# Even heads' factors kept in exchanged order so that one product of 128 columns makes both halves of w, with attention's product in another bank, R K made in four parts, and half of y issued ahead of u1

## The chip, the cores and the metric

The program runs on all eight cores of one Trainium2 chip. Every time is device time in microseconds (us); the time of a run is that of its slowest core. A profile shows one execution on its slowest core, here core 5. PE is the TensorE matmul queue, PEld its weight loads, DVE VectorE, ACT ScalarE, POOL GpSimd, SP the queue that issues most DMAs.

## The reference, cut to what matters

The reference is a trunk of two layers over 1024 tokens of width 1024. Layer 0 has two groups of heads behind one input projection: gated linear attention (GLA, 4 heads) and RWKV-7 (8 heads of 64). Layer 1 is sliding-window attention. The change lies in layer 0. The RWKV part is this recurrence:

```python
def step(S, inp):
    r_t, w_t, k_t, v_t, a_t, b_t = inp
    sa = jnp.einsum('bhvk,bhk->bhv', S, a_t)
    S = S * w_t[:, :, None, :] + sa[..., None] * b_t[:, :, None, :] + v_t[..., None] * k_t[:, :, None, :]
    return S, jnp.einsum('bhvk,bhk->bhv', S, r_t)
...
o_b = o_b + jnp.sum(r * k * r_k.astype(f32), axis=-1, keepdims=True) * v
```

The kernel computes it in 16 chunks of 64 tokens. Inside a chunk the recurrence is a triangular system for each head; its inverse, applied to two factors, is the matrix W of the chunk. Between chunks only the state S is carried. GLA is also chunked:

```python
att = jnp.einsum('bnihd,bnjhd->bnhij', q * jnp.exp(b - ref), k * jnp.exp(ref - b))
att = jnp.where(causal, att, 0.0)
o_intra = jnp.einsum('bnhij,bnjhv->bnihv', att, v)
o_inter = jnp.einsum('bnihd,nbhdv->bnihv', q * jnp.exp(b), S_prev)
```

Of layer 0 every core keeps the state over all tokens and produces outputs only for its last 256 columns (the tail, 4 chunks).

## The kernel before, in words

Stages follow each other in blocks, each ended by a barrier of all engines: project0, invert_chunks (L863), run_chunks (L1185 on), mix_and_out_project, and layer 1. Within a block each engine has its own list of instructions, written out by hand; semaphores are waited for with `after(engine, name, count)`. A wait holds back everything behind it on that engine.

**invert_chunks** takes the 16 chunks in 8 rounds (`ROUNDS`) of two chunks (`STREAMS`, index u), each with four pairs of heads (`PAIRS`, index q). A pair holds its even head in partitions 0 to 63 and its odd head in 64 to 127 (`halves()`). A float32 matmul of the program stands in the trace as two weight loads and two matmul records. The steps of a round r on PE are, in their order: `u1(r)`, `y(r)`, `u0(r+1)`, `w(r)`, `xt1(r+1)`, `turn_a(r+1)`, `a_prod(r+2)`. The helper `crossed` (L936 to L944) records u1, y, turn_a and a_prod at L943, `straight` (L929 to L934) u0 and xt1 at L934, and w has its own L995. All are products of 64 rows, 64 weight columns, and 64 or (y, a_prod) 128 moving columns.
- `xt1` (bank U) is copied by ACT, `keep_xt1` (L1104), into XT1. `turn_a` (bank Y) is copied by ACT, `keep_at` (L1110), into the second factor of L: one instruction over 128 partitions and 512 elements. The first factor of L is written by DVE, `keep_l` (L1037), one instruction of the same size that also multiplies by the mask `strict`.
- `u1` gives DVE's `join_m1` (L1049). `y` waits for keep_l and keep_at, and goes in two halves (two pairs of heads each) into banks Y and U. ACT's `keep_y` (L1118) copies each half into Y, kept as [u, q, factor, 64].
- `u0(r+1)` waits for the first of these copies. DVE's `join_m0` (L1043) takes its product, and `xt1(r+1)` waits for that.
- `w` multiplies each factor of Y with M1: 2 chunks x 4 pairs x 2 factors x 2 heads are 32 matmuls, 64 records. The output's upper or lower half is chosen by `(h + i) % 2`, h the head's parity, i the factor. ACT (L1123) and DVE (L1054) copy the banks of even and of odd heads to WS.
- DVE's order in a round is join_m1(r), keep_l(r+1), join_m0(r+1), keep_w_odd(r), set_x0(r+2). ACT's is keep_ab(r+1), keep_y(r), keep_w_even(r), keep_xt1(r+1), keep_at(r+1).

**run_chunks** steps c from -1 to 16 over the chunks. In step c PE makes `u(c)`, `state(c)` (both recorded at L1270) and the GLA work of a tail chunk g = c - 6: `turn_gla(g)` (L1364), `products_gla(g-1)` (L1374 to L1379), `turn_gla_output(g-2)` (L1388), `attend_gla(g)` (L1349, L1354), and in steps 6, 8, 10 and 11 `r_products` 0 to 3 (L1400). The last turn_gla_output, of chunk 3, stands in step 12 ahead of `state(12)`, and `project_gla` (L1412, eight matmul records of 512 columns a call) begins there. On DVE, `decay(c+1)` is L1436, `state(c)` L1444, `keep_attention` L1463, `keep_gla` L1470 to L1473, `norm_gla` L1480, `gate_gla` L1487, `keep_r_products` L1493. On ACT, `keep_u` is L1525, `stage_r` L1548, `root_gla` L1560, `keep_gla_turn` the 128x384 form of L1520.
PSUM banks: r_products and the transposed GLA outputs both use BANK_R, so turn_gla_output waits for `ar_kept` (keep_r_products) and r_products for `g_gated` (gate_gla). Attention's product uses BANK_A. BANK_G holds the turned V in columns 0 to 255 and the turned keys in 256 to 383.
POOL makes the decayed keys (L858, four instructions of 64x256 a chunk), and at the end of its list R K (L1262): one instruction over 128x1024, once `g_norm` has reached 4.

Of the kernel before, what the change touches and what calls it, by code (L numbers as in the profile page):

```python
# [25 lines left out]
P = 128  # L26
# [7 lines left out]
C = 64  # L34
# [828 lines left out]
def invert_chunks(nc, sb, sem, ctx, psum, A0, BK, XB, WS, GK, GG, small, ident, strict, masks, joint_in, G, KBG, next_tables,  # L863
# [15 lines left out]
    L = [buf(f"L{i}", (STREAMS, PAIRS, 2, C)) for i in range(2)]  # L879
# [32 lines left out]
    with nc.Block() as block:  # L912
# [15 lines left out]
        def _(pe):  # L928
# [49 lines left out]
            def y(r):  # L978

                after(pe, "l_kept", r + 1)  # L980
                after(pe, "at_kept", r + 1)
                for g, bank in enumerate((BANK_Y, BANK_U)):
                    crossed(bank, lambda u, q, rows: XT1[rows, u, q], lambda u, q, rows: L[r % 2][rows, u, q], "y_prod", 2 * C,
                            range(g * PAIRS // 2, (g + 1) * PAIRS // 2))

            def w(r):

                after(pe, "m1_kept", r + 1)
                after(pe, "y_kept", 2 * r + 2)
                for u in both:  # L990
                    for q in range(PAIRS):
                        for i in range(2):
                            for h, rows in halves():
                                out = slice((h + i) % 2 * C, ((h + i) % 2 + 1) * C)
                                last = pe.matmul(psum[out, BANK_W + h, (u * PAIRS + q) * C:(u * PAIRS + q + 1) * C],  # L995
                                                 Y[rows, u, q, 1 - i], M1[rows, u, q], start=True, stop=True)
                last.then_inc(s["w_prod"], 1)
# [6 lines left out]
            for r in range(ROUNDS):  # L1004
                u1(r)
                y(r)
                if r + 1 < ROUNDS:
                    u0(r + 1)
                w(r)
                if r + 1 < ROUNDS:  # L1010
                    xt1(r + 1)
                    turn_a(r + 1)
                if r + 2 < ROUNDS:
                    a_prod(r + 2)

        @block.vector
        def _(dve):
# [14 lines left out]
            def keep_l(r):  # L1032
# [4 lines left out]
                dve.tensor_tensor(L[r % 2][:, :, :, 0, :], by_factor(BANK_A, 0), to_each(strict), ALU.mult).then_inc(s["l_kept"], 1)  # L1037
# [55 lines left out]
        def _(act):  # L1093
# [12 lines left out]
            def keep_at(r):  # L1106
# [3 lines left out]
                act.activation(L[r % 2][:, :, :, 1, :], by_pair(BANK_Y), ACT.Copy).then_inc(s["at_kept"], 1)  # L1110
# [34 lines left out]
def run_chunks(nc, sb, sem, chain, ctx, PS, A0, RT, BK, VT, QK, GV, G, GG, WS, small, ident, upward, tables_in, SG, KBG, GS, gla_norm,  # L1145
# [49 lines left out]
    BANK_GS = (BANK_R, BANK_A)  # L1195

# [19 lines left out]
    def tail_cols(j):  # L1216

        return cols(NP + j)
# [12 lines left out]
    with nc.Block() as block:  # L1231
# [6 lines left out]
        def _(pool):  # L1238
# [23 lines left out]
            pool.tensor_tensor(RT[:], RT[:], BK[:, 0, :, T0:T], ALU.mult).then_inc(s["rk"], 1)  # L1262
            pool.wait_ge(s["rk"], 1)

        @block.tensor
        def _(pe):
# [77 lines left out]
            def attend_gla(j):  # L1344
                after(pe, "gs_set", 1)
                after(pe, "g_att_kept", j)
                for q in R2:
                    for _, rows in halves():
                        last = pe.matmul(PS[BANK_A][rows, q * C:(q + 1) * C], QK[rows, 1, q, tail_cols(j)], QK[rows, 0, q, tail_cols(j)],  # L1349
# [8 lines left out]
            def turn_gla(j):  # L1358
                after(pe, "gp_kept", TILES)
                after(pe, "g_turn_kept", j)  # L1360
                for q in R2:
# [21 lines left out]
            def turn_gla_output(j):  # L1383
                after(pe, "g_norm", j + 1)
                after(pe, "ar_kept", j + 1)
                after(pe, "g_gated", j)
                for q in R2:
                    last = pe.transpose(PS[BANK_R][:, q * P:(q + 1) * P], GO[:, q], ident[:])  # L1388
# [3 lines left out]
            def r_products(j):  # L1392
# [3 lines left out]
                after(pe, "g_gated", j)  # L1396
# [18 lines left out]
            for c in STEPS:  # L1415
# [6 lines left out]
                        (products_gla, g - 1, TAILS), (turn_gla_output, g - 2, LAST),  # L1422
                        (attend_gla, g, TAILS), (r_products, r if r != 2 else -1, TAILS),
# [3 lines left out]
        def _(dve):  # L1427
# [31 lines left out]
            def keep_attention(j):  # L1459
                after(dve, "g_att", j + 1)  # L1460
                after(dve, "g_prod", j)
                after(dve, "zeroed", 1)
                dve.copy_predicated(GA[:], upward[:].unsqueeze(1).to_broadcast([P, GP, C]).bitcast(I32),  # L1463
                                    PS[BANK_A][:, 0:GP * C].rearrange("p (q t) -> p q t", q=GP)).then_inc(s["g_att_kept"], 1)
# [18 lines left out]
            def gate_gla(j):  # L1483
# [3 lines left out]
                dve.scalar_tensor_tensor(out=sg, in0=PS[BANK_R][:, 0:GP * P].rearrange("p (q t) -> p q t", t=C),  # L1487
# [731 lines left out]
```

## Time and profile before

| what | us |
|---|---|
| runs: median, lowest, highest of 3 | 543.19, 539.06, 585.72 |
| the profiled execution | 540.31 |
| its span on core 5, the slowest | 538.5 |
| spans of the other cores | 532.7 to 538.5 |
| PE busy, PEld busy, DVE busy on core 5 | 479.8, 394.0, 351.4 |

The page gives busy times of engines, 40 slices of the span, DMA queues, the chain that ended last and the costliest groups of instructions. The last chain on the page is followed back only over the final 12 us, so what orders the work around the change has to be read from the engines' rows in order of time. In such a row stand the start, the time from the first start to the last end, engine, line, operation, tiles, shapes, count, and in brackets the idle time before it with what ended it. "issue" there is idle time that no other engine's event ended.

### The profile page before, as it was taken

To read this page: it belongs to the slowest core of one execution; us is meant where nothing else is said; L and a number is where in the kernel's file an instruction comes from. 1 tells how busy PE (TensorE), PEld (TensorE's weight loads), DVE (VectorE), ACT (ScalarE), POOL (GpSimd) and SP (SyncE) were. 2 spreads that over 40 slices of the span, in tenths; PEclk is the share of its full clock that TensorE was granted. 3 is DMA by queue.
4 is the path that set the end of the run, shared out by engine and by line. 5 is a ranking of instruction groups with operands and counts; after the bars stand their busy time and mean duration, and the time that the engine had idled before them with its cause. 6 is when DMAs were issued, how large, how long until landed. Compare 5 with 4: busy or idle time off the path is not lost. (4 is left out here: it accounts for less than half of the span.)

```text
span 538.5 us, 12712 instructions; the slowest of 8 cores (532.7 to 538.5 us)
## 1 busy us (share of the span) xinstructions
PE 479.8 (89%) x5392; PEld 394.0 (73%) x5392; DVE 351.4 (65%) x678; ACT 267.3 (50%) x483; POOL 117.3 (22%) x109
## 2 busy tenths in 40 slices
PE   0899986999999999999978878799887998999995
PEld 0799765778787778888868777677764554898983
DVE  1664748694956699999945765377764367484462
ACT  3855956777858245541134444568662242113332
POOL 1301000000002331431340000277332000724501
PEclk9899999899999999999988999899888999999998
DMA  7902121222112421112000000350000097487301
GB/s 227 305 5 43 37 78 39 79 79 51 69 39 79 118 65 45 64 68 83 1 4 4 6 4 5 119 197 4 2 2 1 1 277 269 137 237 250 121 0 41
DMA packets 11433, 43.84 MB, mean 81 GB/s; under 512 B 1936, under 2 KB 3056, under 8 KB 10864
## 3 DMA queue, kind: packets, MB, share of 16 engines
q1 hardware_dynamic: 11376, 43.02, 25.4%
q8 instruction: 43, 0.70, 0.5%
q14 instruction: 14, 0.11, 0.1%
HBM read 42.49 MB, written 0.52 MB: 80 GB/s over the span
## 5 line engine op out<-in xcount | busy, mean ns | idle before, releaser
L239 PE MATMUL ps<-HNH,WH 128*128 128x512 f32 (+2 forms) x208 | 68.3, 347 | 6.5 <-ACT VQ L570 6.5
L239 PE MATMUL ps<-HNL,WH 128*128 128x512 f32 (+2 forms) x208 | 67.1, 341 | 0.0
L230 PE MATMUL ps<-HNH,WH 128*128 128x512 f32 (+2 forms) x176 | 62.5, 355 | 0.0
L230 PE MATMUL ps<-HNH,WL 128*128 128x512 f32 (+2 forms) x176 | 61.3, 348 | 0.0
L230 PE MATMUL ps<-HNL,WH 128*128 128x512 f32 (+2 forms) x176 | 61.2, 348 | 0.0
L858 POOL TENSOR_TENSOR KBG<-BK,G 64x256 f32<-64x256 f32 x60 | 37.2, 639 | 85.3 <-PE ps L1309 84.2
L239 PEld LDWEIGHTS ps<-HNH,WH 128*128 128x128 f32 x208 | 39.9, 192 | 16.1 <-issue 10.9
L239 PEld LDWEIGHTS ps<-HNL,WH 128*128 128x128 f32 x208 | 39.9, 192 | 4.3
L242 PE MATMUL ps<-HNH,WL 128*128 128x512 f32 (+2 forms) x208 | 40.2, 336 | 0.0
L230 PEld LDWEIGHTS ps<-HNH,WH 128*128 128x128 f32 x176 | 33.8, 192 | 5.9 <-issue 2.0
L230 PEld LDWEIGHTS ps<-HNL,WH 128*128 128x128 f32 x176 | 33.8, 192 | 4.1
L230 PEld LDWEIGHTS ps<-HNH,WL 128*128 128x128 f32 x176 | 33.8, 192 | 3.9
L242 PEld LDWEIGHTS ps<-HNH,WL 128*128 128x128 f32 x208 | 32.9, 189 | 4.1
L366 POOL TENSOR_TENSOR WL<-WR,WH 128x1024 fp32r<-128x1024 f32 x8 | 20.3, 2540 | 44.8 <-PE ps L230 38.9
L366 POOL TENSOR_TENSOR WL<-SG,WH 128x1024 fp32r<-128x1024 f32 x1 | 2.4, 2383 | 120.6 <-PE ps L230 120.6
L1525 ACT ACTIVATE VSU<-ps 64x256 f32<-64x256 f32 x32 | 12.1, 378 | 29.5 <-PE ps L1270 29.0
L568 ACT ACTIVATE RAW<-ps,par 128x512 f32<-128x512 f32 (+1 forms) x22 | 14.2, 646 | 24.4 <-PE ps L230 24.4
L384 PE MATMUL ps<-ident,BK 128*128 128x128 f32 x64 | 10.9, 324 | 15.8 <-DVE BK L676 15.4
L1444 DVE TENSOR_TENSOR VSU<-VQ,ps 64x256 f32<-64x256 f32 x30 | 12.5, 417 | 18.5 <-PE ps L1270 18.2
L823 DVE TENSOR_TENSOR VQ<-VQ 128x480 f32<-128x480 f32 (+14 forms) x30 | 23.8, 793 | 1.0
L1828 POOL CAST WO1H<-BK 128x1024 fp32r<-128x1024 f32 x8 | 8.5, 1062 | 70.9 <-POOLq L1596 53.5
L366 POOL TENSOR_TENSOR WL<-RAW,WH 128x1024 fp32r<-128x1024 f32 x6 | 15.2, 2529 | 34.9 <-PE ps L230 25.0
(313 smaller groups left out, 1133.8 us busy)
## 6 DMA issues: line engine op xcount, KB each, us to landing
WR<-in_w0t SPq DMA_DIRECT2D x15, 512.0 KB, 4.0
GV<-in_w1t SPq DMA_DIRECT2D x10, 512.0 KB, 5.3
BK<-in_x SPq DMA_DIRECT2D x8, 512.0 KB, 12.1
A<-in_w0t SPq DMA_DIRECT2D x8, 512.0 KB, 4.6
WO<-in_wout SPq DMA_DIRECT2D x1, 4096.0 KB, 17.2
BK<-in_wout SPq DMA_DIRECT2D x1, 4096.0 KB, 22.5
W1B<-in_w1t SPq DMA_DIRECT2D x8, 512.0 KB, 5.1
RAW<-in_w0t SPq DMA_DIRECT2D x6, 512.0 KB, 3.8
```

The costliest lines, as they stand in the source:

```text
L230: last = pe.matmul(out, a, b, start=(k == 0 and i == 0), stop=(k == n - 1 and i == 2))
L239: pe.matmul(out, ah, b, start=(k == 0 and i == 0), stop=False)
L242: last = pe.matmul(out, lows(k)[0], highs(k)[1], start=False, stop=(k == n - 1))
L366: ins = pool.tensor_tensor(WL[:, n % 2], landing(n), WH[:, n % 3].bitcast(F), ALU.subtract)
L384: last = pe.transpose(PS[4 + g % 4][:, j * P:(j + 1) * P], XR[:, 2 * i + j, k * P:(k + 1) * P], ident[:])
L568: act.activation(RAW[:, n % 2, c0 + 1:c0 + 1 + width], bank[:, 0:width], ACT.Copy, scale=mu)
L823: link(dve.tensor_tensor(step[:, :, :, 0:r], step[:, :, :, 0:r], x[:, :, :, r:r + 1].to_broadcast([P, 2, NC, r]), ALU.mult))
L858: last = pool.tensor_tensor(KBG[d % 2][rows, :, at_half, :], BK[rows, i, :, cols(d)], G[rows, :, d:d + 1].to_broadcast([C, PAIRS, C]), ALU ...
L1444: ins = dve.tensor_tensor(of_parity(VS[(c + 1) % 2][rows], e), SD[rows], by_pair(BANK_S, rows), ALU.add)
L1525: ins = act.activation(of_parity(VU[c % 2][rows], e), by_pair(BANK_U, rows), ACT.Copy)
L1828: pool.tensor_copy(high[:, k, :], raw[:, k, :]).then_inc(wo1_split, 1)
```

## The change

Three edits in invert_chunks: L gets the layout [pair, 4 slots, 64] in which both factors of a chunk lie side by side, the even heads' two factors in exchanged order. keep_l and keep_at then write different slots for the upper and the lower partitions, in two instructions of 64 partitions each. w becomes one matmul per chunk, pair and head with 128 weight columns. y is called in two halves, the first ahead of u1.

Three edits in run_chunks: attention's product moves to columns 384 to 511 of BANK_G (with waits that keep it apart from the copy and the writes of the other columns), and the turned outputs to the second half of the first 512 columns of BANK_A. turn_gla_output no longer waits for ar_kept, r_products no longer for g_gated, and r_products 0, 1 and 3 stand ahead of attend_gla in a step. R K is made in four instructions of 128x256.

```diff
-    L = [buf(f"L{i}", (STREAMS, PAIRS, 2, C)) for i in range(2)]
+    L = [buf(f"L{i}", (PAIRS, 2 * STREAMS, C)) for i in range(2)]
+    inner, outer = slice(1, 3), slice(0, 4, 3)
+    upper, lower = (rows for _, rows in halves())
+    slots = (((upper, inner), (lower, outer)), ((upper, outer), (lower, inner)))
...
-            def y(r):
+            def y(r, g):
 
                 after(pe, "l_kept", r + 1)
+                after(pe, "xt1_kept", r + 1)
                 after(pe, "at_kept", r + 1)
-                for g, bank in enumerate((BANK_Y, BANK_U)):
-                    crossed(bank, lambda u, q, rows: XT1[rows, u, q], lambda u, q, rows: L[r % 2][rows, u, q], "y_prod", 2 * C,
-                            range(g * PAIRS // 2, (g + 1) * PAIRS // 2))
+                crossed((BANK_Y, BANK_U)[g], lambda u, q, rows: XT1[rows, u, q], lambda u, q, rows: L[r % 2][rows, q, 2 * u:2 * u + 2], "y_prod", 2 * C,
+                        range(g * PAIRS // 2, (g + 1) * PAIRS // 2))
...
-                        for i in range(2):
-                            for h, rows in halves():
-                                out = slice((h + i) % 2 * C, ((h + i) % 2 + 1) * C)
-                                last = pe.matmul(psum[out, BANK_W + h, (u * PAIRS + q) * C:(u * PAIRS + q + 1) * C],
-                                                 Y[rows, u, q, 1 - i], M1[rows, u, q], start=True, stop=True)
+                        for h, rows in halves():
+                            last = pe.matmul(psum[:, BANK_W + h, (u * PAIRS + q) * C:(u * PAIRS + q + 1) * C],
+                                             Y[rows, u, q].rearrange("p k t -> p (k t)"), M1[rows, u, q], start=True, stop=True)
...
             for r in range(ROUNDS):
+                y(r, 0)
                 u1(r)
-                y(r)
+                y(r, 1)
...
-                dve.tensor_tensor(L[r % 2][:, :, :, 0, :], by_factor(BANK_A, 0), to_each(strict), ALU.mult).then_inc(s["l_kept"], 1)
+                for rows, at in slots[0]:
+                    ins = dve.tensor_tensor(L[r % 2][rows, :, at, :], by_factor(BANK_A, 0)[rows].rearrange("p u q t -> p q u t"),
+                                            strict[rows].unsqueeze(1).unsqueeze(1).to_broadcast([C, PAIRS, STREAMS, C]), ALU.mult)
+                ins.then_inc(s["l_kept"], 1)
...
-                act.activation(L[r % 2][:, :, :, 1, :], by_pair(BANK_Y), ACT.Copy).then_inc(s["at_kept"], 1)
+                for rows, at in slots[1]:
+                    ins = act.activation(L[r % 2][rows, :, at, :], by_pair(BANK_Y)[rows].rearrange("p u q t -> p q u t"), ACT.Copy)
+                ins.then_inc(s["at_kept"], 1)
...
+    ATT = slice(GP * (P + C), GP * (P + 2 * C))
...
-            pool.tensor_tensor(RT[:], RT[:], BK[:, 0, :, T0:T], ALU.mult).then_inc(s["rk"], 1)
-            pool.wait_ge(s["rk"], 1)
+            for q in R4:
+                pool.tensor_tensor(RT[:, q], RT[:, q], BK[:, 0, q, T0:T], ALU.mult).then_inc(s["rk"], 1)
+            pool.wait_ge(s["rk"], PAIRS)
...
-                        last = pe.matmul(PS[BANK_A][rows, q * C:(q + 1) * C], QK[rows, 1, q, tail_cols(j)], QK[rows, 0, q, tail_cols(j)],
+                        last = pe.matmul(PS[BANK_G][rows, ATT][:, q * C:(q + 1) * C], QK[rows, 1, q, tail_cols(j)], QK[rows, 0, q, tail_cols(j)],
...
             def turn_gla(j):
                 after(pe, "gp_kept", TILES)
                 after(pe, "g_turn_kept", j)
+                after(pe, "g_att_kept", j)
...
             def turn_gla_output(j):
                 after(pe, "g_norm", j + 1)
-                after(pe, "ar_kept", j + 1)
                 after(pe, "g_gated", j)
                 for q in R2:
-                    last = pe.transpose(PS[BANK_R][:, q * P:(q + 1) * P], GO[:, q], ident[:])
+                    last = pe.transpose(PS[BANK_A][:, (GP + q) * P:(GP + q + 1) * P], GO[:, q], ident[:])
...
             def r_products(j):
                 after(pe, "staged_r", j + 1)
                 after(pe, "gs_set", 1)
                 after(pe, "ar_kept", j)
-                after(pe, "g_gated", j)
...
-                        (products_gla, g - 1, TAILS), (turn_gla_output, g - 2, LAST),
-                        (attend_gla, g, TAILS), (r_products, r if r != 2 else -1, TAILS),
+                        (products_gla, g - 1, TAILS), (turn_gla_output, g - 2, LAST), (r_products, r if r != 2 else -1, TAILS),
+                        (attend_gla, g, TAILS),
...
             def keep_attention(j):
                 after(dve, "g_att", j + 1)
+                after(dve, "g_turn_kept", j + 1)
```

keep_attention then reads columns 384 to 511 of BANK_G, and gate_gla reads the turned outputs from BANK_A.

## Rows read from the trace of the kernel before

**Rows 1.** Spans and granted TensorE clock by core.
```profile
core 4: 532.7 us, clock 0.982
core 5: 538.5 us, clock 0.972
```

**Rows 2.** Core 5 by stretches: busy of PE, PEld, DVE, ACT, POOL; clock; DMA.
```profile
384.00:388.00 4.00, 3.72 (x55) 3.64 (x56) 2.21 (x6) 1.68 (x7) 0.00 (x0) 0.62 0.02 6
398.00:402.00 4.00, 3.69 (x34) 3.11 (x36) 1.77 (x5) 1.89 (x5) 0.18 (x1) 0.58 0.01 4
408.00:412.00 4.00, 3.81 (x21) 2.06 (x22) 2.25 (x6) 0.00 (x0) 0.00 (x0) 0.61 0.00 0
```

**Rows 3.** One round of invert_chunks on core 5 in order of time.
```profile
305.78 1.01 PEld L934 LDWEIGHTS ps<-M0I,X0I 64*64 64x64 f32 x32
...
307.77 0.26 PEld L943 LDWEIGHTS ps<-ident,A 64*64 64x64 f32 x11 [0.64 <-issue]
...
308.29 0.60 ACT L1110 ACTIVATE L1I<-ps 128x512 f32<-128x512 f32 x1 [0.71 <-PE ps L943]
...
309.30 0.90 PEld L943 LDWEIGHTS ps<-L1I,XT1I 64*64 64x64 f32 x31
...
309.62 0.74 DVE L1049 COPY_PREDICATED M1I<-MK,ps 128x512 f32<-128x512 int32 x1 [0.33 <-PE ps L943]
310.06 1.08 ACT L1118 ACTIVATE YI<-ps 128x512 f32<-128x512 f32 x2 [0.31 <-PE ps L943]
310.26 0.67 DVE L1037 TENSOR_TENSOR L0I<-ps,MK 128x512 f32<-128x512 f32 x1
...
311.86 0.54 PEld L934 LDWEIGHTS ps<-XT0I,AB0I 64*64 64x64 f32 x16 [0.51 <-issue]
...
312.27 1.07 PEld L995 LDWEIGHTS ps<-M1I,YI 64*64 64x64 f32 x64
...
312.59 0.74 DVE L1043 COPY_PREDICATED M0I<-MK,ps 128x512 f32<-128x512 int32 x1 [1.65 <-PE ps L934]
313.38 1.01 PEld L934 LDWEIGHTS ps<-M0I,X0I 64*64 64x64 f32 x32
```

**Rows 4.** DMA queues from 277 to 345 us: packets, MB, share.
```profile
q8 instruction: 15, 0.25, 1.6%
```

**Rows 5.** Weight loads of 128 columns, core 5: layer 1 and project0.
```profile
503.05 0.97 PEld L1901 LDWEIGHTS ps<-V,PT 128*128 128x128 f32 x8
...
78.31 0.31 PEld L440 LDWEIGHTS ps<-GV,SG 32*128 32x128 f32 x8 [0.35 <-issue]
```

**Rows 6.** ACT copy of 64 partitions and 512 elements, core 5.
```profile
401.45 0.59 ACT L1537 ACTIVATE VSU<-ps 64x512 f32<-64x512 f32 x1
```

**Rows 7.** run_chunks on core 5 in order of time, steps 7 to 13.
```profile
376.95 1.26 DVE L1436 TENSOR_TENSOR VQ<-VSU,G 64x256 f32<-64x256 f32 x2
...
384.28 1.43 PE L1400 MATMUL ps<-WS,BK 128*64 128x64 f32 x32 [1.21 <-DVE SG L1487]
...
397.51 0.69 DVE L1493 TENSOR_TENSOR WS<-ps,upward 128x512 f32<-128x512 f32 x1
...
398.31 0.41 PE L1388 MATMUL ps<-ident,KTOK 128*128 128x128 f32 x2 [2.15 <-issue]
...
404.47 2.89 DVE L1436 TENSOR_TENSOR VQ<-VSU,G 64x256 f32<-64x256 f32 x2
404.71 2.37 POOL L1262 TENSOR_TENSOR RT<-RT,BK 128x1024 f32<-128x1024 f32 x1 [0.45 <-DVE KTOK L1480]
...
407.40 0.69 DVE L1493 TENSOR_TENSOR WS<-ps,upward 128x512 f32<-128x512 f32 x1
408.19 0.41 PE L1388 MATMUL ps<-ident,KTOK 128*128 128x128 f32 x2 [3.19 <-issue]
...
409.33 5.15 PE L1412 MATMUL ps<-WO,SG 128*128 128x512 f32 x8
...
417.60 3.70 PE L1412 MATMUL ps<-WO,SG 128*128 128x512 f32 x8
```

More of the change, by code:

```diff
@@ L1463, in keep_attention @@
                 dve.copy_predicated(GA[:], upward[:].unsqueeze(1).to_broadcast([P, GP, C]).bitcast(I32),
-                                    PS[BANK_A][:, 0:GP * C].rearrange("p (q t) -> p q t", q=GP)).then_inc(s["g_att_kept"], 1)
+                                    PS[BANK_G][:, ATT].rearrange("p (q t) -> p q t", q=GP)).then_inc(s["g_att_kept"], 1)
             def keep_gla(j):
@@ L1486, in gate_gla @@
                 sg = SG[:, 0:4, cols(j)]
-                dve.scalar_tensor_tensor(out=sg, in0=PS[BANK_R][:, 0:GP * P].rearrange("p (q t) -> p q t", t=C),
+                dve.scalar_tensor_tensor(out=sg, in0=PS[BANK_A][:, GP * P:2 * GP * P].rearrange("p (q t) -> p q t", t=C),
                                          scalar=gla_norm, in1=sg, op0=ALU.mult, op1=ALU.mult).then_inc(s["g_gated"], 1)
```

## The prediction

> **What bounds the kernel now.** I read the spans of the cores first: the slowest have 538.5 us, the fastest 532.7 [rows 1]. In the stretches of core 5 the clock falls to 0.58 to 0.62 three times in run_chunks, each time behind idle time of PE [rows 2]. Then I read both stages in order of time, where each wait shows.
>
> In invert_chunks a round takes 7.60 us, from one xt1 to the next (305.78 to 313.38) [rows 3]. The chain is: xt1, ACT's copy, turn_a, keep_at (ends 308.89), y, keep_y, u0, join_m0 (ends 313.33), xt1. PE's own queue fits equally tight: w's loads run from 312.27 to 313.34. Two gaps in this chain are ended by no other engine: 0.64 in turn_a and 0.51 in u0. In every round they stand three records earlier, 256 instructions apart (a round has 256 loads, 256 matmuls and 6 separate waits). The instruction queue moved 15 packets, 0.25 MB, in 68 us: some 16.5 KB each, one per 256 instructions of PE [rows 4]. Gap end to gap end is 4.09 us here (307.77 to 311.86) and the round of about two such blocks takes 7.60, so I read 3.8 us as the least time for 256 instructions: **fetching is a bound beside the chain.**
>
> In run_chunks PE stands before three steps that wait for a shared bank: 1.21 at r_products 1 (for gate_gla), 2.15 at turn_gla_output of chunk 2 (for keep_r_products, ended 398.20) and 3.19 at that of chunk 3 (for keep_r_products at 407.40) [rows 7]. The last is late because the second instruction of decay (L1436) ran beside POOL's R K: 2.89 for two, done 0.28 after POOL, against 1.26 beside the short instructions that make decayed keys [rows 7].
>
> **The change, part by part.**
>
> *w.* Its 32 matmuls become 16 of 128 weight columns. Now 64 loads take 1.07, or 17 ns apiece, in four tiles of the array: 67 ns from load to load in one tile [rows 3]. Eight loads of 128 columns take 0.97 on the full array, 0.11 to 0.12 apiece with the overlap of the last [rows 5]. Whether two tiles of 64 rows load at the same time no row of w shows; four tiles of 32 rows do, eight loads in 0.31 [rows 5]. So 16 loads in each of two tiles: 16 x 0.11 = 1.8, 0.7 more than now. Bounds: 32 x 0.017 = 0.5 if only the count mattered, 32 x 0.11 = 3.5 if the tiles load in turn. I take 1.8, by the row with the same width.
>
> *keep_l and keep_at.* Each becomes two instructions of 64 partitions with 512 elements. ACT's of that shape takes 0.59 [rows 6], as long as one over 128 partitions (0.60); DVE's 0.67 will hardly differ (bounds 0.34 and 0.67 apiece). So +0.60 for keep_at, +0.67 for keep_l.
>
> *y ahead of u1.* The first half no longer stands behind u1 (0.5), the second still does, and u1 now stands behind half of y (0.4) and so behind keep_at. join_m1 gets later by that and takes keep_l and join_m0, queued behind it on DVE, with it. ACT's keep_ab, the DMAs and POOL are passed by nothing.
>
> *The round anew*, from xt1 at 0, with the gaps taken out: keep_xt1 ends at 1.80, keep_at (two) at 3.02, first half of y 3.15 to 3.55, u1 to 4.05 (product there at 4.30), join_m1 to 5.10, keep_l (two) to 6.45, join_m0 to 7.20, xt1 at 7.25. On PE: keep_y's first copy ends at 4.4, u0 4.55 to 5.5, w 5.5 to 7.3. Both end together, as now. The same working for the kernel before gives 6.1 without the gaps, 1.5 below what it takes; the gaps of the two blocks fill this.
> Fetching: 518 instructions a round become some 457 (64 fewer, about 3 waits more): 457/256 x 3.8 = 6.8. It is below 7.3, so the gaps should go but for a little where the list is densest (turn_a to the second half of y: 256 instructions in 3.6). Round: 7.35, or 0.25 to 0.3 less. Seven of them: -2.1. The last round has no fetch limit to win back: +0.6 keep_at, about +0.3 u1, +0.7 w: +1.6. **invert_chunks: -0.5.** Bounds: the round at 6.8 gives -4, at 8.5 +8.
>
> *r_products 1.* Its 1.21 goes; it starts as turn_gla_output ends. But attend_gla, now behind its 1.0, makes keep_gla_turn, then stage_r and keep_u later on ACT, so of 1.2 I keep 0.7. In step 6, where no wait was, the same order puts these 1.0 ahead of the same copies and costs, by my estimate, 0.4. r_products 2 waits for nothing now: 0. The other new waits (turn_gla and keep_attention) are for copies done well before: 0, up to +0.5 where ACT is late.
>
> *turn_gla_output 2.* It stands ready at the end of products_gla; 2.15 of idle goes [rows 7], and u(11) is next in PE's list, held then only by state(10)'s sum, which DVE makes two steps ahead of keep_r_products. Of 2.15 I take -2.0, bounds -1.0 to -2.3.
>
> *Chunk 3 and R K in parts.* turn_gla_output 3 no longer waits. The next to be late is project_gla, which still waits for keep_r_products and gate_gla. With parts of 0.6 (2.37/4) the decay waits for one part, as beside the decayed keys (also 0.6 each), 1.26 instead of 2.89 for two [rows 7]. That is 1.6 earlier. state(12) also leaves PE ahead of it, 0.3. -1.9, bounds -0.6 (DVE gets no turn between parts) to -2.4.
> Sum of run_chunks: -0.7 + 0.4 - 2.0 - 1.9 = **-4.2**.
>
> *Clock.* The eight records of project_gla take 5.15 behind the long idle time and 3.70 later [rows 7]: 1.45 for one stretch at 1.2 instead of 2.4 GHz. The other two [rows 2] take 4 x 0.4 = 1.6 of PE's work at most; where other engines bound the steps less, I take 1.2 each. Cores without them are up to 5.8 shorter [rows 1]. If all three go: -3.8; if none, 0. The slowest of eight cores counts, and short idle times (1.3 before project_gla) remain: I give back 1.0.
>
> **Sum:** 540.3 - 0.5 - 4.2 - 3.8 + 1.0 = 532.8, **533 us**. 540.3 is the profiled execution (span 538.5, 1.8 around it); the median of the runs is 2.9 higher.
>
> **The rivals.**
> - *The gaps are no fetch limit and stay.* "Runtime: NRT & Kernel Launch" of the Trainium skill, section "Instruction fetch mechanics", says that fetching is hidden, since the sequencer dispatches slower than the memory is filled. By that rule the trace disagrees, as the gaps stand every 256 instructions. Without a fetch limit, what now adds 1.5 to a round's chain would stay with it: 7.3 + 1.3 = 8.6, +7 over seven rounds, 540. For it speaks only that the gaps are uneven (none to 1.2).
> - *Fetching is the only bound* and my chain is too long (w at its lower bound, DVE at 0.34): 6.8 a round, 529. Against it: the row of ACT's 64 partitions.
> - *The clock stays low.* PE still idles in steps 11 and 12, and one of eight cores keeps two or three stretches: 536.
> - *Slower: w's two tiles load in turn.* w takes 3.5 and ends PE's list of the round at 9.1: +1.5 in seven rounds, +3.4 in the last, 14 in all, 547. It decides once a round is beyond 8.7, where it eats the 8 of run_chunks. Against it: four tiles load together [rows 5].
> - *The edits in run_chunks do nothing* since another wait follows each at once: 540. Against it: operands of all three steps are ready by the rows.
>
> **How the numbers follow.** Forecast 0.52; clock stays 0.17; gaps stay 0.11; fetch the only bound 0.10; run_chunks does nothing 0.05; slower 0.05. Range 527 to 540: it leaves out the slower case and the edges. A measurement here tells about 2% from no change. 2% is 529.5 by the profiled time and 532.3 by the median; the fetch case and the lower side of the forecast reach there: faster 0.25, within 2% 0.71, slower 0.04.
>
> **What would show it.** w's loads: 32 of 128 columns, over 1.8. keep_at and keep_l: two of 0.6 to 0.67. Rounds of 7.3 to 7.4 with gaps under 0.3. No idle PE ahead of L1388 in steps 10 and 12; R K in four of 0.6 and decay(12) at 1.3; project_gla some 6 earlier in its stage on core 5, its first eight records in 3.7. Clock above 0.9 at the three places. Wrong: a round over 7.7, or a low clock in the same places on most cores.

## The result and the profile after

The kernel with the change takes 534.77 us in the median of seven runs (lowest 533.64), the kernel before, run in turn with it, 542.18 (lowest 539.06). The ratio is 0.9888 with a 95% interval of 0.9859 to 0.9917: 1.1% faster, within the 2%. 533 was forecast. Both lists hold one or two runs well above the rest, in which some cores ran at a lower mean clock; the medians count them, the ratio leaves them out. The profiled execution of after took 535.0.

The spans of the cores of after (span and mean granted clock; the fastest, the slowest, and core 5, which the rows of before show in [rows 1]):

```profile
core 5: 533.1 us, clock 0.980
core 7: 529.5 us, clock 0.988
```

The gain is not spread over the stages as forecast. For each core of both profiles I took three stretches: invert_chunks from the first set_x0 to the first transpose of run_chunks, run_chunks from there to mix's first matmul, and what comes after. "Last" is the time from the start of the last join_m0 to the first transpose of run_chunks. Means over the eight cores, in us, with lowest and highest core:

| | before | after | difference |
|---|---|---|---|
| project0 and what else is ahead | 279.2 | 277.8 | -1.4 |
| invert_chunks | 65.4 (63.4 to 67.1) | 68.0 (66.8 to 68.9) | +2.6 |
| one round of six, mean | 7.62 | 7.61 | 0.0 |
| last | 8.43 | 9.71 | +1.3 |
| run_chunks | 83.3 (81.6 to 86.4) | 77.1 (76.4 to 78.5) | -6.2 |
| mix and layer 1 | 107.6 | 108.5 | +0.9 |

So run_chunks carries the whole gain and more, and invert_chunks got longer where I had forecast 0.5 less. The first and last lines of the table lie in code that the change does not touch; they move by 1 to 2 between other kernels too (277.5 to 279.2 and 107.6 to 108.8 over all profiles here), and I do not explain them.

**A round of invert_chunks.** The round of after that answers to [rows 3], core 5 in order of time:

```profile
305.52 1.01 PEld L937 LDWEIGHTS ps<-M0I,X0I 64*64 64x64 f32 x32 [0.18 <-DVE M0I L1048]
306.71 0.60 ACT L1109 ACTIVATE XT1I<-ps 128x512 f32<-128x512 f32 x1 [0.59 <-PE ps L937]
307.21 1.20 ACT L1116 ACTIVATE L1I<-ps 64x512 f32<-64x512 f32 x2
308.52 0.45 PEld L946 LDWEIGHTS ps<-L1I,XT1I 64*64 64x64 f32 x16 [0.76 <-issue]
309.28 0.60 ACT L1125 ACTIVATE YI<-ps 128x512 f32<-128x512 f32 x1 [0.25 <-PE ps L946]
309.74 0.73 DVE L1054 COPY_PREDICATED M1I<-MK,ps 128x512 f32<-128x512 int32 x1 [0.68 <-PE ps L946]
309.99 1.04 PEld L937 LDWEIGHTS ps<-XT0I,AB0I 64*64 64x64 f32 x32
310.37 1.38 DVE L1040 TENSOR_TENSOR L0I<-ps,MK 64x512 f32<-64x512 f32 x2
311.10 1.86 PEld L996 LDWEIGHTS ps<-M1I,YI 64*128 64x128 f32 x32
311.78 0.73 DVE L1048 COPY_PREDICATED M0I<-MK,ps 128x512 f32<-128x512 int32 x1
313.03 1.01 PEld L937 LDWEIGHTS ps<-M0I,X0I 64*64 64x64 f32 x32
```

Follow it from keep_at (L1116): its second instruction ends at 308.41, y's first half starts 0.11 later, keep_y (L1125) copies it until 309.88, u0 (L937) starts at 309.99, w (L996) right behind it at 311.10, xt1 right behind w at 313.03. join_m0 had ended at 312.51. So the round is 7.51 and what ends it is PE's own list behind keep_at: w decides, with 0.52 to spare for DVE. The two idle times "issue" of 0.64 and 0.51 of [rows 3] are gone; the 0.76 left ahead of y is the wait for keep_at.

They are not gone in every round. Once, on half the cores, one comes back in the middle of w, and the last of the seven rounds takes 8.35 to 8.63:

```profile
326.12 0.52 PEld L996 LDWEIGHTS ps<-M1I,YI 64*128 64x128 f32 x7
327.43 1.52 PEld L996 LDWEIGHTS ps<-M1I,YI 64*128 64x128 f32 x25 [0.79 <-issue]
```

Another round is longer on every core (8.13 from join_m0 to join_m0, and the next 7.05), and that is no stop of PE: VectorE has eleven small instructions in it, 2.14 us in all, ahead of join_m1. The kernel before has them too.

```profile
300.63 2.14 DVE L1067 TENSOR_TENSOR small<-small,GG 128x2 f32<-128x2 f32 x11
```

**run_chunks.** The stretches that answer to [rows 2] and those around them, core 5 of after (busy times of PE, PEld, DVE, ACT, POOL; then the granted clock):

```profile
384.00:388.00 4.00, 4.00 (x77) 3.50 (x78) 2.29 (x8) 3.21 (x11) 1.54 (x3) 1.00 0.00 0
398.00:402.00 4.00, 2.75 (x58) 2.19 (x54) 3.34 (x9) 3.42 (x12) 3.40 (x5) 1.00 0.00 0
402.00:406.00 4.00, 3.26 (x8) 1.44 (x8) 2.17 (x6) 0.53 (x1) 1.43 (x3) 1.00 0.00 0
```

The clock stays at 2.4 GHz where it had fallen to 1.2. Each of the eight cores of before had one to three such stretches between 380 and 413; in after none has. And in order of time, answering to [rows 7]:

```profile
379.98 0.66 PE L1374 MATMUL ps<-ident,GV 128*64 128x128 f32 x8 [0.72 <-DVE GA L1472]
...
394.36 0.44 PE L1397 MATMUL ps<-ident,KTOK 128*128 128x128 f32 x2
...
400.19 1.28 DVE L1444 TENSOR_TENSOR VQ<-VSU,G 64x256 f32<-64x256 f32 x2
400.43 0.38 PE L1397 MATMUL ps<-ident,KTOK 128*128 128x128 f32 x2
400.45 2.98 POOL L1271 TENSOR_TENSOR RT<-RT,BK 128x256 f32<-128x256 f32 x4 [0.54 <-DVE KTOK L1489]
401.51 0.69 DVE L1502 TENSOR_TENSOR WS<-ps,upward 128x512 f32<-128x512 f32 x1
402.74 3.67 PE L1420 MATMUL ps<-WO,SG 128*128 128x512 f32 x8 [1.19 <-DVE SG L1496]
```

turn_gla_output (L1397) of chunks 2 and 3 has no idle time of its own ahead of it in PE's list. R K stands in four instructions and takes 2.98 in all, longer than the 2.37 of the one, but the decay beside it (L1444) takes 1.28 where it took 2.89. project_gla's first eight records take 3.67 where they took 5.15, and begin 7.6 earlier in the stage (57.6 after its start, 65.2 before). One wait is new: turn_gla (L1374) stands 0.72 for keep_attention (L1472).

### The profile page after: what moved, and what is told of

It is laid out like the page before. It is cut to its first block and busy times, and to the rows that moved or that the text cites. A ratio compares the mean times of both kernels' runs of the same rounds, so it can differ in the third digit from the quotient of the medians.

```text
span 533.1 us, 12223 instructions; the slowest of 8 cores (529.5 to 533.1 us)
## 1 busy us (share of the span) xinstructions
PE 481.8 (90%) x5136; PEld 396.5 (74%) x5136; DVE 353.5 (66%) x686; ACT 272.9 (51%) x491; POOL 118.8 (22%) x112
## 5 line engine op out<-in xcount | busy, mean ns | idle before, releaser
L239 PEld LDWEIGHTS ps<-HNH,WH 128*128 128x128 f32 x208 | 40.6, 195 | 16.4 <-issue 10.9
L823 DVE TENSOR_TENSOR VQ<-VQ 128x480 f32<-128x480 f32 (+14 forms) x30 | 26.0, 867 | 1.0
L1452 DVE TENSOR_TENSOR VSU<-VQ,ps 64x256 f32<-64x256 f32 x30 | 12.5, 417 | 14.0 <-PE ps L1279 13.7
```

The costliest lines, as they stand in the source:

```text
L239: pe.matmul(out, ah, b, start=(k == 0 and i == 0), stop=False)
L823: link(dve.tensor_tensor(step[:, :, :, 0:r], step[:, :, :, 0:r], x[:, :, :, r:r + 1].to_broadcast([P, 2, NC, r]), ALU.mult))
L1452: ins = dve.tensor_tensor(of_parity(VS[(c + 1) % 2][rows], e), SD[rows], by_pair(BANK_S, rows), ALU.add)
```

## The experiments

Stage times are again means over the eight cores of the profiled execution; "median round" is the median over all cores and their six rounds, measured from one start of join_m0 to the next.

**The two halves of the change.** Theory: the gain is all in run_chunks. Rival: the stages trade with each other, since every one of them is followed by the next.

```diff
  inv_only:  run_chunks as before the change, invert_chunks as after
  run_only:  invert_chunks as before the change, run_chunks as after
```

> The three edits in invert_chunks alone, run_chunks as before. Theory: they save nothing. invert_chunks takes 1 to 3 us longer than before on a core with the same clock (first round +0.9, six rounds of 7.5 instead of 7.6, last round +1.3), so the time is that of before plus 1 to 3: 541 to 544, ratio 1.002 to 1.006. Rival (the edits together carry the gain): below 538, invert_chunks shorter than 64.

> The edits in run_chunks alone, invert_chunks as before. Theory: the whole gain is here. run_chunks 76 to 78.5 us on every core (before 81.6 to 86.4), invert_chunks 63 to 67, ratio 0.984 to 0.988, 531 to 534, so 1 to 3 below the changed kernel. Rival (the clock stays low in the tail for want of the invert edits, or the gain needs both): ratio 0.99 or above.

inv_only: 541.96 (ten runs), ratio 0.9994 (0.9962 to 1.0026); invert_chunks 68.3, run_chunks 82.8. run_only: 536.51, ratio 0.9875 (0.9802 to 0.9947); 66.0 and 77.2. Within 0.6 each stage has the time that it has in the kernel with the same form of it, whatever the other stage is, so the rival falls, and the gain is that of run_chunks. The three edits of invert_chunks make that stage 2.0 to 2.9 longer (68.0 and 68.3 against 65.4 and 66.0). In the time of the whole kernel no loss is shown: inv_only came out below the 1.002 to 1.006 that was expected, and run_only's interval holds the 0.9888 of the full change. Its 536.51 is above the 531 to 534 expected, its ratio inside what was expected. That leaves open which of three edits loses.

**What each edit of invert_chunks is worth.** The kernel `rev` keeps w at 128 columns and y ahead of u1 and gives up only the new layout of L. The exchanged order is then made by reading: y's moving operand takes the two factors of an even head backwards.

```diff
-    L = [buf(f"L{i}", (PAIRS, 2 * STREAMS, C)) for i in range(2)]
+    L = [buf(f"L{i}", (STREAMS, PAIRS, 2, C)) for i in range(2)]
...
-  lambda u, q, rows: L[r % 2][rows, q, 2 * u:2 * u + 2]
+  lambda u, q, rows: L[r % 2][rows, u, q, ::(-1 if (rows.start // C + u) % 2 == 0 else 1)]
...
-                for rows, at in slots[1]:
-                    ins = act.activation(L[r % 2][rows, :, at, :], ...)
-                ins.then_inc(s["at_kept"], 1)
+                act.activation(L[r % 2][:, :, :, 1, :], by_pair(BANK_Y), ACT.Copy).then_inc(s["at_kept"], 1)
```

keep_l likewise is one instruction again.

> The changed kernel, but L in its old layout and keep_l and keep_at each one instruction over 128 partitions again; y reads the two factors of even heads in exchanged order through its moving operand instead, so w can stay one product of 128 columns. Theory (a round is keep_at, half of y, u1, join_m1, keep_l, join_m0, and on PE u0 and w of 1.9): keep_at 0.6 shorter takes u0 and w with it, so a round goes from 7.51 to 6.9, near the 6.8 of 457 instructions at 3.8 per 256; invert_chunks 4 to 5 us shorter than in the changed kernel; 529 to 531, ratio to before 0.977 to 0.982. Rival (the doubled copies lie beside w and cost nothing): rounds stay at 7.5. Rival (fetching is slower than 3.8 at this density): rounds 7.2 to 7.4 with gaps that no engine ends.

rev: 532.82, ratio 0.9836 (0.9797 to 0.9875), median round 6.91, invert_chunks 63.5. The round and the stage (4.5 shorter) came out as expected, the time 1.8 above 529 to 531. ACT and y of core 5 in one round, and the weight loads of another, of 6.91:

```profile
302.00 0.60 ACT L1103 ACTIVATE XT1I<-ps 128x512 f32<-128x512 f32 x1 [0.48 <-PE ps L934]
302.50 0.60 ACT L1109 ACTIVATE L0I<-ps 128x512 f32<-128x512 f32 x1
303.21 0.46 PEld L943 LDWEIGHTS ps<-L0I,XT1I 64*64 64x64 f32 x16 [0.16 <-issue]
303.24 0.67 PE L943 MATMUL ps<-L0I,XT1I 64*64 64x128 f32 x16
...
329.10 1.01 PEld L934 LDWEIGHTS ps<-M0I,X0I 64*64 64x64 f32 x32
...
331.51 0.46 PEld L943 LDWEIGHTS ps<-L0I,XT1I 64*64 64x64 f32 x16 [0.16 <-issue]
...
332.97 1.04 PEld L934 LDWEIGHTS ps<-XT0I,AB1I 64*64 64x64 f32 x32
334.08 1.86 PEld L993 LDWEIGHTS ps<-M1I,YI 64*128 64x128 f32 x32
336.01 1.01 PEld L934 LDWEIGHTS ps<-M0I,X0I 64*64 64x64 f32 x32
```

keep_at (L1109) is one instruction of 0.60, and the 0.76 ahead of y has become 0.16. Behind y come u0 (332.97), w (334.08) and xt1 (336.01) with no wait between them, so here too PE's list behind keep_at ends the round. Reading backwards costs y nothing that shows: its 16 products take 0.67 in rev, and in the changed kernel as well:

```profile
308.55 0.67 PE L946 MATMUL ps<-L1I,XT1I 64*64 64x128 f32 x16 [0.55 <-ACT L1I L1116]
```

From there, single edits were put back or taken out:

```diff
  at_split (rev, and):
-                act.activation(L[r % 2][:, :, :, 1, :], by_pair(BANK_Y), ACT.Copy).then_inc(s["at_kept"], 1)
+                for _, rows in halves():
+                    ins = act.activation(L[r % 2][rows, :, :, 1, :], by_pair(BANK_Y)[rows], ACT.Copy)
+                ins.then_inc(s["at_kept"], 1)
  rev_noy (rev, and):
-                y(r, 0)
                 u1(r)
+                y(r, 0)
                 y(r, 1)
```

> The kernel with L in its old layout (rounds of 6.91) with one thing more: keep_at is made in two instructions of 64 partitions again, keep_l in one. Theory A (keep_at stands on the chain by way of y, keep_y and u0, behind which w ends PE's list; keep_l ends long before join_m0 is needed): rounds of 7.4 to 7.5, all of the difference to the changed kernel. Theory B (keep_l's second instruction costs as much, as I priced it): rounds of 7.0 to 7.2, the rest is keep_l's. Theory C (the layout of 64-column slots, not the count of copies, made it slow): 6.9 to 7.0.

> The kernel with L in its old layout, and u1 ahead of both halves of y again. Theory A (the first half of y ahead of u1 brings keep_y and u0 forward by half a microsecond, which counts as w ends PE's list): rounds of 7.3 to 7.5. Theory B (fetching at 6.8 and the wait for keep_at hide it): 6.9 to 7.0. Theory C (u1 late makes join_m1 and join_m0 late): rounds below 6.9.

With run_only (none of the edits) and the full change at the ends, the five kernels form a ladder:

| kernel | w in one | y ahead | keep_at in two | keep_l in two | median round | last | invert_chunks |
|---|---|---|---|---|---|---|---|
| run_only | no | no | no | no | 7.60 | 8.53 | 66.0 |
| rev_noy | yes | no | no | no | 7.23 | 9.34 | 65.3 |
| rev | yes | yes | no | no | 6.91 | 9.70 | 63.5 |
| at_split | yes | yes | yes | no | 7.51 | 10.28 | 67.5 |
| the change | yes | yes | yes | yes | 7.51 | 9.71 | 68.0 |

keep_at's second instruction costs 0.60 in every round and 0.58 in the last part, the whole of its length: it stands on the path through y, keep_y, u0 and w. keep_l's second costs a round nothing, as join_m0 has 0.5 to spare; it shows only in the first round (10.9 against 10.2 on cores at full clock), where nothing covers it, and seems to be had back in "last", which is counted from a later join_m0. y ahead of u1 is worth 0.32 a round. w in one product is worth 0.37 a round although its loads take 0.8 longer, and costs that 0.8 in the last part. Theory A held for at_split. For rev_noy its mechanism did, with 7.23 a little under its 7.3 to 7.5. The stage column mixes in how many cores had a stretch at 1.2 GHz at the start (five to seven of eight), so the rounds are the better measure. The whole times are one run each: rev_noy 532.84, at_split 535.8. The first does not differ from rev's 532.82, so of y ahead of u1 only the stage shows the gain.

**Why a longer w makes a round shorter.** My reason was the fetching of PE's instructions. Two kernels keep w short and differ in the number of instructions:

```diff
  w_two (the change, and):
-                        for h, rows in halves():
-                            last = pe.matmul(psum[:, BANK_W + h, ...], Y[rows, u, q].rearrange("p k t -> p (k t)"), M1[rows, u, q], ...)
+                        for i in range(2):
+                            for h, rows in halves():
+                                k = (h + i) % 2
+                                last = pe.matmul(psum[k * C:(k + 1) * C, BANK_W + h, ...], Y[rows, u, q, k], M1[rows, u, q], ...)
  w_half (w_two, and):
-                for u in both:
+                for u in (0,):
```

w_half leaves out w of every second chunk, so its outputs are wrong and only its times count.

> The changed kernel with w in two products of 64 columns again, everything else as changed: 64 loads and 64 matmul records for w instead of 32 and 32, so some 521 instructions a round instead of 457. w's loads take 1.07 again instead of 1.9, off PE's list. Theory (fetching 256 instructions takes at least 3.8): the round is 7.6 to 7.8, longer than the 7.51 of the changed kernel although w is 0.8 shorter, with a gap that no engine ends at every 256 instructions. Rival (no limit by fetching, the chain over join_m0 decides): 7.0 to 7.1 a round.

> The changed kernel, but w is made only for the first of a round's two chunks, and as before the change in two products of 64 columns per head: 32 matmuls (64 loads) a round as in the changed kernel, but each 64 wide. w of the second chunk is left out. Both this kernel and the one with all of w in 64-column products keep w short (0.55 and 1.07 of loads); they differ in instructions: 457 against 521 a round. Theory A (PE's instruction fetch bounds a round at about 3.8 us for 256 instructions, else w's 1.86 is the end of PE's list): w ends 1.3 earlier, join_m0 then decides, rounds of 6.9 to 7.1 without idle time after every 256 instructions; the other kernel had about 8.0 with it. Theory B (the idle times belong to short weight loads or to the halves of y, not to the count): they stay, rounds of 7.5 to 8.

w_two (542.06 in one run): median round 8.11, mean 8.04, invert_chunks 70.4. w_half: 7.05, 7.23, 63.2; the 7.05 is join_m0's, as its row below shows. The rival of w_two (7.0 to 7.1) is excluded, but 8.0 to 8.1 is also above the 7.6 to 7.8 that the theory gave. In the rows of w_two, weight loads of core 5, the idle times stand 256 instructions apart, as before the change:

```profile
308.13 0.26 PEld L946 LDWEIGHTS ps<-ident,A 64*64 64x64 f32 x12 [0.62 <-issue]
...
309.96 0.46 PEld L946 LDWEIGHTS ps<-L1I,XT1I 64*64 64x64 f32 x16 [0.73 <-issue]
...
312.56 1.07 PEld L998 LDWEIGHTS ps<-M1I,YI 64*64 64x64 f32 x63
314.00 1.01 PEld L937 LDWEIGHTS ps<-M0I,X0I 64*64 64x64 f32 x32 [0.36 <-DVE M0I L1050]
314.87 0.37 PEld L946 LDWEIGHTS ps<-ident,A 64*64 64x64 f32 x13
315.89 0.37 PEld L946 LDWEIGHTS ps<-ident,A 64*64 64x64 f32 x18 [0.65 <-issue]
```

turn_a (`ident,A`) breaks off in the middle, here with 12 loads of `ident,A` behind the stop, one round later with 13 ahead of it, and no engine ends the idle time. From 308.13 to 315.89 are two such blocks, 7.76 or 3.88 for 256 instructions. Why the round is longer than theory gave, the 0.36 ahead of xt1 shows: in all 48 rounds of w_two (six on each core) xt1 still waits for join_m0. The stops stand within the chain and lengthen it, so the round is more than the larger of the two bounds. In w_half, with 457 instructions, the stops are gone from this place, and w is followed by the wait that the chain asks for:

```profile
309.17 0.59 PEld L998 LDWEIGHTS ps<-M1I,YI 64*64 64x64 f32 x32
310.75 1.01 PEld L937 LDWEIGHTS ps<-M0I,X0I 64*64 64x64 f32 x32 [0.99 <-DVE M0I L1050]
311.63 0.60 PEld L946 LDWEIGHTS ps<-ident,A 64*64 64x64 f32 x31
```

Theory A held for w_half. The 0.99 also has room for the w that is left out (0.5 of loads), so it is the 64 instructions that make the difference, and not w's length. I counted PE's instructions in the traces of all cores: with 518 to 521 a round, PE stands idle by more than 0.2 us at 57 to 94 of 96 places that are 256 instructions apart (67 in before, 63 in run_only, 94 in y_only, 57 in w_two); with 457 at 4 of 80 in after, 2 in rev, none in rev_noy, and 18 in w_half. From one stop to the next are 3.41 to 4.20 us in before, 3.88 in the mean; all its blocks of 256 take 3.79 in the mean. So the 3.8 that I called the least time is an average.

So instructions bound a round beside the chain, by their number. Only the effect of the number is shown, not the mechanism: the instruction queue moved 15 packets from 277 to 345 us in w_two and 13 in w_half. "Runtime: NRT & Kernel Launch" of the Trainium skill, section "Instruction fetch mechanics", has an engine's instructions fetched in blocks of 256 and the fetch hidden by the slower dispatch; the block agrees with the trace, the hiding does not, with 0.35 to 1.23 us of idle weight loading at 67 of 96 blocks of the kernel before.

y_only puts the same question to the kernel before: of the change in invert_chunks it has only the first half of y ahead of u1.

> Of the change in invert_chunks only the first half of y ahead of u1; layout, copies and w as before the change (64 loads of w, some 519 instructions a round); run_chunks as in the changed kernel. Theory A (fetching bounds the round of the kernel before): rounds stay at 7.5 to 7.8, and invert_chunks at 64 to 67. Theory B (the chain bounds it): rounds of 7.1 to 7.3, invert_chunks 2 to 3 shorter than that. Theory C (later join_m1 costs more): rounds above 7.9.

y_only (537.44): rounds 7.82 in the mean over all cores (6.89 to 9.15), against 7.59 in run_only and the 0.32 *gained* by the same edit where w is one product. The median round is 7.92, and invert_chunks 67.8. With 519 instructions the round does not get shorter with the chain: Theory B is refuted. Theory A's 7.5 to 7.8 (and 64 to 67 for the stage) are missed from above, and the median lies just above the 7.9 from which Theory C counts. But C's reason does not hold: a later join_m1 would delay join_m0, and xt1 waits for join_m0 in no round of y_only. PE stops at 94 of 96 blocks of 256 instead of 63 in run_only; why so much more often is open.

**The three parts of run_chunks.** Each puts one edit back.

```diff
  rk_whole:
-            for q in R4:
-                pool.tensor_tensor(RT[:, q], RT[:, q], BK[:, 0, q, T0:T], ALU.mult).then_inc(s["rk"], 1)
-            pool.wait_ge(s["rk"], PAIRS)
+            pool.tensor_tensor(RT[:], RT[:], BK[:, 0, :, T0:T], ALU.mult).then_inc(s["rk"], 1)
+            pool.wait_ge(s["rk"], 1)
  ar_wait:
             def turn_gla_output(j):
                 after(pe, "g_norm", j + 1)
+                after(pe, "ar_kept", j + 1)
  att_first:
-  (turn_gla_output, g - 2, LAST), (r_products, r if r != 2 else -1, TAILS), (attend_gla, g, TAILS),
+  (turn_gla_output, g - 2, LAST), (attend_gla, g, TAILS), (r_products, r if r != 2 else -1, TAILS),
```

> The changed kernel with R K made in one instruction of 128x1024 again. Theory A (the decay behind R K is held by POOL's instruction while it runs): decay(12) takes 2.5 to 2.9 for its two instead of 1.3, state(12) and project_gla start 1.3 to 1.6 later, run_chunks 77.5 to 80 against 76.4 to 78.5, and on some cores a stretch at 0.6 of the clock near the start of project_gla. Theory B (R K in parts does nothing, the banks did it all): decay(12) and run_chunks as in the changed kernel, within 0.4.

> The changed kernel, but turn_gla_output waits again until keep_r_products has copied the products of the same chunk. Theory A (this wait cost 2.0 in step 10 and about as much again in step 12, and the idle time lowered the clock): idle time of 1.2 to 2.2 ahead of the turned outputs of chunk 2 and 1.0 to 2.5 ahead of those of chunk 3, run_chunks 79.5 to 82, with stretches at 0.6 of the clock on most cores. Theory B (another wait follows each at once): run_chunks within 0.6 of the changed kernel's 76.4 to 78.5.

> The changed kernel with attention's product ahead of r_products in every step again, as before the change; the banks stay exchanged. Theory A (my terms: the order costs 0.4 in step 6 and costs 0.5 of the 1.2 gained in step 8): run_chunks 0.5 to 1.0 shorter than in the changed kernel. Theory B (the order is worth something, since r_products fill the time in which PE waits for ACT): run_chunks 0.3 to 1.0 longer. Theory C: within 0.3, the order is nothing.

| kernel | run_chunks, mean | lowest core | cores with a stretch at 1.2 GHz between 390 and 412 |
|---|---|---|---|
| before | 83.3 | 81.6 | 8 |
| the change | 77.1 | 76.4 | 0 |
| rk_whole | 80.0 | 78.1 | 5 |
| ar_wait | 79.7 | 78.7 | 4 |
| att_first | 76.5 | 75.6 | 0 |

rk_whole: VectorE and GpSimd of core 4:

```profile
401.55 2.90 DVE L1443 TENSOR_TENSOR VQ<-VSU,G 64x256 f32<-64x256 f32 x2
...
401.81 2.37 POOL L1270 TENSOR_TENSOR RT<-RT,BK 128x1024 f32<-128x1024 f32 x1 [0.88 <-DVE KTOK L1488]
```

The decay is at 2.90 again (0.41 and 2.48 for its two instructions) and ends 0.28 after POOL. Against the lowest core of the change, the only core with no stretch at 1.2 GHz in the stage loses 1.7 (78.1), those with one from 405 or 407 on alone 3.3 (79.7 to 79.8): the clock about doubles the price of the delay. "SBUF — State Buffer" of the Trainium skill, section "Who interferes with whom", has VectorE and GpSimd share one pair of ports, an exclusive lock, and a VectorE instruction with two SBUF inputs contend with a GpSimd instruction that reads SBUF. These rows agree: the decay and R K both read two tiles of SBUF, and the second instruction of the decay ended only behind all of R K.

ar_wait: the turned outputs of chunks 2 and 3, PE of core 0:

```profile
397.07 0.41 PE L1398 MATMUL ps<-ident,KTOK 128*128 128x128 f32 x2 [2.53 <-issue]
...
404.39 0.41 PE L1398 MATMUL ps<-ident,KTOK 128*128 128x128 f32 x2 [2.13 <-issue]
```

Both waits are back with 2.53 and 2.13. The cores without a stretch at 1.2 GHz lose only 2.3 of these 4.7. What fills the other half without the wait was not tested; the 1.19 for gate_gla ahead of project_gla in after is part of it. Its profiled run took 538.9, that of rk_whole 539.42, beside 544.29 for before on the same chip. The mean of 79.7 is in Theory A's 79.5 to 82, the lowest core's 78.7 below it; 2.53 is above the 1.2 to 2.2 expected, and four cores, not most, had a stretch at 1.2 GHz. Theory B's 0.6 is excluded.

att_first: 533.91 in its one run, run_chunks 0.8 shorter on cores without a stretch at 1.2 GHz (75.6). r_products ahead of attention's product costs what I took for it: Theory A's 0.5 to 1.0.

**The two together.** rev_att is rev with att_first's order.

> The changed kernel with two parts of it given up: L has its old layout, so keep_l and keep_at are one instruction each (y reads the two factors of even heads in reverse order, so that w stays one product of 128 columns), and attention's product stands ahead of r_products again. If the gains of the two alone add up (0.6 a round in six rounds and more in the first; 0.7 in run_chunks): rounds of 6.9, run_chunks 75.5 to 76.8, spans 523 to 530, a median of 530 to 532.5. If the order matters only because of the longer invert_chunks: run_chunks 76.4 to 78.5 and 532 to 534.

rev_att: 530.73 (six runs), ratio 0.9808 (0.9773 to 0.9844); median round 6.92, run_chunks 76.1 in the mean and 75.6 at least. It beats both kernels: 1.9% under before and, by the two ratios, 0.8% under the change; the two were not run beside each other, only each beside before, but their intervals do not meet. The gains add up, as the first of the two expectations had it.

## Why the prediction was right, and where it was not

The time came out 1.8 from the forecast, in the range and of the forecast sign, but two steps of the sum missed in opposite directions. That it came out so near is in part luck.

*What bounds the kernel.* Right in both stages, with one misreading. The fetch limit was read from spacing alone, and the number of instructions does count (w_two against w_half, y_only). But 3.8 is no least time: single blocks between stops take from 3.41 us, 3.79 is the average of before. And where both bounds are near, the round is longer than either (8.1 in w_two).

*w: 1.8.* Measured 1.86, 58 ns apiece or 0.116 from load to load in a tile. Two tiles of 64 rows load together.

*keep_at +0.60, keep_l +0.67.* Measured 1.20 and 1.38 for two, as priced, and VectorE took as long over 64 partitions as over 128. On the path the first counts in full (at_split), the second only in the first round.

*The round, 7.35, and invert_chunks, -0.5:* **this step failed.** The median round is 7.51, the mean 7.61 with the stops left in some, against 7.62 before. I had placed w at 5.5 to 7.3 after xt1; it ran from 5.58 to 7.44, with xt1 at 7.51. The ladder gives the terms, by an estimate: without stops the round before would take 7.23 - 0.8 = 6.4 (rev_noy without w's longer loads), where I had worked out 6.1; and 6.4 + 0.8 - 0.3 + 0.6 = 7.5, where I had 7.3. Each row was priced well and the sum was 0.2 short, of a gain of 0.25 that eight rows had to carry. I also gave the first round a share of this gain. It has no round ahead of it to hide its copies, and both second instructions stand on its path: 9.9 became 10.9 on cores at full clock, 12.5 became 12.9 on those with a stretch at 1.2 GHz there. And I said that the idle times "should go"; one of 0.8 us came back on half the cores. The last round was right in sum (+1.6 forecast, +1.3 measured) and term by term: 0.6, 0.3 and 0.7 against 0.58, 0.36 and 0.81 in the ladder. Together invert_chunks is +2.6 in the mean of the cores: +1.3 from the last round and +1.4 from the first. Of the latter 0.4 to 1.0 is the change, and the rest is that in after seven of eight cores, before four, had a stretch at 1.2 GHz at its start. Over the kernels here this is found on three to seven cores, so it is not shown to come from the change.

*run_chunks, -4.2.* Right as far as it can be told from the clock, and so are its parts where they were tested. At the lowest core it is -5.2; but that core had one stretch at 1.2 GHz before, which in rk_whole is worth 1.6 (79.7 against 78.1), so by estimate some -3.6 without it; my clock term had 1.2 for such a stretch, which would leave -4.0. R K: 1.6 forecast, 1.7 measured. Order: 0.4 + 0.5 forecast, 0.8 measured. turn_gla_output's wait: 2.0 in step 10 forecast, 2.3 measured for the waits of steps 10 and 12 together. The 1.2 of r_products 1 no run put back. R K's parts are 0.75 each, not 0.6. The new wait of turn_gla is 0.72 where I had bounded it by 0.5; it is for keep_attention, which in VectorE's list stands behind three instructions of keep_gla.

*Clock, -3.8 and 1.0 given back.* The prediction took the fastest cores of before for cores without a low stretch; each had one at least. On core 5 run_chunks went from 86.4 to 77.3, -9.1, where the terms give -7.0. All three stretches went, and nothing was given back between 380 and 410; a stretch at 344 to 348, the start of run_chunks, stands on three cores before and on five in after. So the give-back should have been nearer to 0: the second miss, in the kernel's favour.

*The sum.* By core 5 the span went from 538.5 to 533.1: invert_chunks -0.3 (67.1 to 66.8, since core 5 is the one core of after at full clock there), run_chunks -9.1, the stages ahead +1.3, the stages behind +2.7. My sum had -7.5. The 2.7 behind has a stretch at 1.2 GHz at 475 in it, in layer 1, that I had no row for.

*The rivals.* "The gaps are no fetch limit" is refuted (by its own terms, +7 in seven rounds and +1.6 in the last, it would have given 542, not 540). "Fetching is the only bound" is refuted too, as a round of 457 instructions took 7.51. "The clock stays low" is refuted, and "w's tiles load in turn" by 1.86. "The edits in run_chunks do nothing" is refuted by run_only, rk_whole and ar_wait.

## What to carry to other kernels

Price a copy on a chain as a term of its own: one instruction over 128 partitions and two over 64 take 0.60 and 1.20, and a layout that needs two can cost more than the matmuls it saves. If the operand's order is all that matters, let the reader of the tile reverse it; here that was free. Where PE's list is a dense row of short instructions, count them per round. Here 256 took 3.8 to 3.9 us in the mean in the two kernels in which xt1 never waited for join_m0 (rounds of 7.62 with 518, of 7.82 with 519). A round whose chain is shorter than its count gives does not follow the chain, and where the two are near, expect more than the larger. A short wait of PE late in a stage is worth at most its length (2.3 of 4.7 in ar_wait) and, where the clock falls behind it, about as much again (3.3 against 1.7 in rk_whole).

## What the runs showed of the hardware

- A stream of small float32 loads and matmuls of PE stood still at 57 to 94 of 96 places 256 instructions apart when its round held 518 to 521 of them; with 457 at 0 to 18 of 80. The stops of before were 3.41 to 4.20 us apart.
- A weight load of 64 rows and 128 columns takes 58 ns apiece on two tiles together (1.86 for 32), against 17 ns for 64 by 64 on four tiles (1.07 for 64).
- A VectorE multiplication of 64x256 beside one GpSimd instruction of 2.37 took until the end of that one (2.90 for two); beside parts of 0.75 the two took 1.28.
- Reading a moving operand backwards in its outer dimension took as long as forwards (0.67 for 16 products of 128 columns).
- rev's median round of 6.91 is PE's list behind keep_at, not fetching: PE stopped at 2 of its 80 blocks of 256, and single blocks went by in 2.84 us.
